# Splits of the late experts' weights: four per row-tile in the merge and three more in the projection, in place of five per tile of the recurrent mixer

## The chip, the cores and the metric

The kernel runs on one core of a Trainium2 chip. The metric is device time in microseconds for one launch. The kernel before takes 1542.94 us, the median of three runs (1539.14 to 1547.66).

## What is computed

One step of a decoder layer on 1024 prompt tokens and 64 sample tokens (8 sequences of 8). The reference, cut to what matters here:

```
proj = x_ext @ w_in                                   # one combined input projection, D = 1024
y_a  = rwkv7_scan(...);  y_b = retention_chunked(...) # the recurrent mixer, in chunks of 128 tokens
mix  = concat(y_a, y_b) @ w_out
h    = LayerNorm(alpha * x + mix)
coarse, fine = h @ router_coarse_w, h @ router_fine_w # top-1 of 4 groups, top-2 of its 4 experts
h    = LayerNorm(alpha * h + sum of two of the 16 experts: (silu(h w1) * (h w3)) w2)
out  = h + RMSNorm(sigmoid(h W_pg) * (p W_pp))        # per-layer embedding
```

The large products run in float16 with float32 operands split in two: hi = float16(64 w) and lo = float16(64 w - hi), and three products hi*hi, hi*lo, lo*hi. So the weights of all 16 experts, float32 in the input `wx`, must be split before the experts run. This is done in chunks of 128 partitions x 1024 columns: 6 chunks per expert, 96 in all (`CHUNKS`). A chunk is loaded (512 KB), ScalarE writes its high half (`split_hi`), VectorE its low half (`split_lo`), and the pair (512 KB) is stored to a DRAM tensor `ws`. The experts read `ws` later, expert by expert. Which stage splits which chunk is what the change alters; the arithmetic is the same.

## The kernel before, in words

The stages follow each other: `project`, `mixer`, `merge`, `route`, `experts`, `finish`. Engines run their own instruction streams in order and wait on semaphores; the order of work is written out by hand. Each stage ends with all engines meeting.

**project.** 72 steps: 8 slices of output columns, 9 row-tiles of 128 rows each. A step is 24 products on TensorE into one of six PSUM banks; VectorE (in the second half VectorE and ScalarE in turn) empties the bank into a staging tile, and SP stores it. Beside this, one chunk per step is split: `pair_hi_at(step)` on ScalarE and `pair_lo_at(step)` on VectorE, each after the emptying of that step's bank. GpSimd's queue loads and stores the chunks through a ring of four buffers (L331 to L340). `EARLY_CHUNKS`, 61, are split here; the first at step `first_step` = 72 - 61 - 3 = 8.

**mixer.** Eight recurrent tiles of 128 tokens and a ninth for the samples. The code is tile 0, a hardware loop of three rounds of two tiles, tile 7, and the sample tile. Within a tile there are transposes (`turn`), Gram products, a triangular inverse by doubling (`level` 1 to 6: TensorE multiplies, ScalarE copies X out of PSUM, GpSimd masks ET, VectorE adds into M and MT), then the state update and the normalisation. The next tile's elementwise work (`f_...`) is woven in between. In tiles 0 to 6 five chunks are split as well (`TILE_CHUNKS` = 5, 35 in all), with two buffers: `raw` lies in the space of `s0T`, `pair` in that of `r0`, the tiles that later hold the sample tokens' initial states. ScalarE itself issues the loads (`fetch`, L1204) and the stores (`put`, L1210) from its own queue. Its high halves stand after `lower_off` (chunks 0 and 1), after `f_loraT` (2 and 3) and at the end of the tile (4); VectorE's low halves stand around `f_mix`, after `f_z`, and in `tail` before `moments_a` (L1489). SP loads `s0T` and `r0` only after all 35 pairs are stored (L722).

**merge.** Nine row-tiles; the last has the 64 sample rows. At the beginning `w_out`, already in SBUF, is split in eight pieces. Then for row-tile t: 48 products of yT with w_out (`mix`, L1904) on TensorE; VectorE adds x (L1980) and normalises (L1773 to L1782, with a power on GpSimd, L1880), which gives h; ScalarE copies h to `h_rows` (L1946) and SP stores that; TensorE transposes h (`turn`, L1913), ScalarE copies that to hs (L1952), TensorE multiplies by the router's weights (`router`, L1920), VectorE adds a bias (`logits_of`, L1971). TensorE's order is mix(t+1), turn(t), router(t). GpSimd loads yT and x for row-tile t+2 after the power of t (L1872, L1876). ScalarE and VectorE split yT of t+2 (`split`: L195 into yh, L200 into yl), ScalarE between the copy of h(t) and the copies to hs(t), VectorE between h(t) and the logits of t; mix(t+2) waits for that. `merge` splits no expert chunks before the change.

A line that belongs to a helper stands for all its users: L195 is `split_hi`, L200 is `split_lo`.

Of the kernel before, what the change touches and what calls it, by code (L numbers as in the profile page):

```python
# [32 lines left out]
F16 = mybir.dt.float16  # L33
# [65 lines left out]
TILE_CHUNKS = 5  # L99
EARLY_CHUNKS = CHUNKS - TILE_CHUNKS * (NT - 1)  # L100
# [384 lines left out]
def mixer(nc, const, arena, proj, fconst, s0T_d, r0_d, yT_d, wkv_p, ret_p, wkv_s, ret_s, w_out, wo_in, wx, ws, sorted_h):  # L485

    signals = []
    with ExitStack() as ctx:
# [75 lines left out]
        raw = [s0T[:].rearrange("p b q d -> p (b q d)")[:, CHUNK * n:CHUNK * n + CHUNK] for n in range(2)]  # L564
        pair = [r0[:].rearrange("p b q d -> p (b q d)")[:, CHUNK * n:CHUNK * n + CHUNK].bitcast(F16).rearrange("p (h c) -> p h c", h=2) for n in range(2)]
# [85 lines left out]
        raw_in = [sig(f"raw_in{n}", 1, 16) for n in range(2)]  # L651
        pair_out = [sig(f"pair_out{n}", 1, 16) for n in range(2)]
        pair_a = sig("pair_a", TILE_CHUNKS)
        pair_d = sig("pair_d", TILE_CHUNKS)
# [32 lines left out]
        def _(sp):  # L687
# [34 lines left out]
            for n in range(2):  # L722
                sp.wait_ge(pair_out[n].sem, 16 * ((TILE_CHUNKS * (NT - 1) - n + 1) // 2))
# [376 lines left out]
        def _(act):  # L1100
# [100 lines left out]
            def fetch(t, u, m):  # L1201

                at = (u + m) % 2
                act.dma_start(raw[at], wx[EARLY_CHUNKS + TILE_CHUNKS * t + m]).then_inc(raw_in[at].sem, 16)  # L1204

            def put(t, u, m):

                act.wait_ge(pair_d.sem, pair_d.at(t, m + 1))
                at = (u + m) % 2
                act.dma_start(ws[EARLY_CHUNKS + TILE_CHUNKS * t + m], pair[at]).then_inc(pair_out[at].sem, 16)  # L1210

            def has_chunks(t):
                return not (isinstance(t, int) and t == NT - 1)

            def renew(t, u):
                if later(t, 1):
                    put(t - 1, 1 - u, TILE_CHUNKS - 1)
                if has_chunks(t):
                    if later(t, 1):
                        fetch(t, u, 0)  # L1220
                    fetch(t, u, 1)

            def swap(t, u, m):
                if has_chunks(t):
                    put(t, u, m)
                    if m + 2 < TILE_CHUNKS:
                        fetch(t, u, m + 2)

            def chunk(t, u, i, m):

                if not has_chunks(t):
                    return
                at, earlier = (u + m) % 2, TILE_CHUNKS * i + (TILE_CHUNKS * u + m) // 2
                if later(t, 1) or m >= 2:
                    act.wait_ge(pair_out[at].sem, 16 * earlier)
                act.wait_ge(raw_in[at].sem, 16 * (earlier + 1))
                split_hi(nc.scalar, pair[at][:, 0], raw[at], W_SCALE).then_inc(pair_a.sem, 1)

# [17 lines left out]
            def start():  # L1256
                yT_a.prime(act)
                fetch(0, 0, 0)
                const.wait(act)
                eye(0)  # L1260
                f_lora(0, 0)
                f_kksq(0)
                f_loraT(0)
                f_z(0, 0)
                f_gate(0, 0)
                f_exp(0, 0)

            def body(t, u, i):
                turn(t)
                renew(t, u)  # L1270
# [5 lines left out]
                chunk(t, u, i, 0)  # L1276
                chunk(t, u, i, 1)
                level(t, 3, lambda: swap(t, u, 0))
                f_lora(t + 1, 1 - u)
                swap(t, u, 1)  # L1280
# [3 lines left out]
                chunk(t, u, i, 2)  # L1284
                chunk(t, u, i, 3)
# [5 lines left out]
                swap(t, u, 2)  # L1291
# [1561 lines left out]
```

## Time and profile before

| | us |
|---|---|
| median of 3 runs | 1542.94 |
| the profiled execution | 1543.43 |
| its span, first to last instruction | 1541.7 |
| TensorE busy | 1300.5 (84%) |
| VectorE busy | 924.8 (60%) |
| ScalarE busy | 470.1 (30%) |
| GpSimd busy | 405.7 (26%) |

The busy time is an average over stages: which engine is scarce changes from stage to stage, so the views below are read by stage and by tile. In a view of busy time a row gives the stretch, its length, then for PE (TensorE), PEld (its weight loads), DVE (VectorE), ACT (ScalarE) and POOL (GpSimd) the busy us with the count of instructions, then the clock that TensorE was granted (1 is full), the busy share of the 16 DMA engines and GB/s. In a timeline a row gives start, duration, engine, line, operation, tiles written <- read, shape, count, and in brackets how long the engine sat idle before it and what ended that.

### The profile page before, as it was taken

What the parts mean: (1) busy time and instruction counts of PE and PEld (TensorE: products, weight loads), DVE (VectorE), ACT (ScalarE), POOL (GpSimd) and SP (SyncE); (2) the same over time, 40 slices, a digit from 0 to 9 for tenths busy, and PEclk for the clock granted to TensorE, in tenths of its full rate; (3) what the DMA queues carried; (4) which work ended last, traced back from release to release, by engine and by line L of the source; (5) the groups of instructions that cost most, each with busy time, mean ns of one, the idle gap of its engine ahead of it and who ended that gap; (6) DMA issues with size and microseconds to landing.
All of it is one profiled execution on the core that took longest, in us unless ns stands there. A gap on an engine that the chain in (4) does not pass through costs nothing. (4 is left out here: it accounts for less than half of the span.)

```text
span 1541.7 us, 31703 instructions
## 1 busy us (share of the span) xinstructions
PE 1300.5 (84%) x12154; PEld 811.5 (53%) x12155; DVE 924.8 (60%) x1534; ACT 470.1 (30%) x801; POOL 405.7 (26%) x455
## 2 busy tenths in 40 slices
PE   6999999958888887888988389950999999977987
PEld 3555566627676666666776145530455555533443
DVE  5466544446898698798896754441333433436775
ACT  3233333323443343333331122210222332322232
POOL 0022222203446346256451111205000000002231
PEclk9999999978988899999996689975999999987999
DMA  9899999979634434434400633338988995332431
GB/s 388 307 372 368 373 342 335 324 280 388 236 112 170 171 111 170 171 111 170 163 16 1 224 115 116 116 123 330 380 334 332 353 362 209 136 147 85 164 113 55
DMA packets 108940, 338.17 MB, mean 219 GB/s; under 512 B 9745, under 2 KB 43153, under 8 KB 106393
## 3 DMA queue, kind: packets, MB, share of 16 engines
q1 hardware_dynamic: 63000, 168.42, 29.4%
q0 software_dynamic: 31136, 114.57, 20.7%
q10 hardware_dynamic: 14688, 53.48, 9.5%
q8 instruction: 92, 1.51, 0.4%
q14 instruction: 24, 0.19, 0.0%
HBM read 203.53 MB, written 132.94 MB: 218 GB/s over the span
## 5 line engine op out<-in xcount | busy, mean ns | idle before, releaser
L317 PE MATMUL pj_ps<-pj_wh,pj_xh 128*128 128x448 f16 (+1 forms) x576 | 196.1, 340 | 14.3 <-DVE pj_wl L200 14.3
L317 PE MATMUL pj_ps<-pj_wh,pj_xl 128*128 128x448 f16 (+1 forms) x576 | 196.1, 340 | 0.0
L317 PE MATMUL pj_ps<-pj_wl,pj_xh 128*128 128x448 f16 (+1 forms) x576 | 196.1, 340 | 0.0
L2298 PE MATMUL ex_ps<-ex_w,ex_xh 128*128 x512 | 154.0, 383 | 2.6 <-issue 1.6
L200 DVE SCALAR_TENSOR_TENSOR pj_xT<-pj_xT 128x1024 f16<-128x1024 f32 x61 | 74.6, 1224 | 77.3 <-ACT pj_xT L195 77.3
L195 ACT ACTIVATE pj_xT<-pj_xT 128x1024 f16<-128x1024 f32 x61 | 64.3, 1054 | 133.3 <-DMA pj_xT<-in_wx 105.6
L1685 POOL TENSOR_TENSOR mx_ET<-mx_L,arena 128x256 f32<-128x256 f32 x80 | 78.9, 1006 | 97.3 <-ACT mx_L L1148 86.7
L2298 PE MATMUL ex_ps<-ex_w,ex_xl 128*128 x256 | 97.8, 382 | 0.0
L880 PE MATMUL mx_ps<-mx_M,mx_ET 64*64 64x64 f32 x1344 | 62.1, 246 | 40.6 <-POOL mx_ET L1685 14.9
L2404 DVE SCALAR_TENSOR_TENSOR ex_th<-ex_th,ex_ps 128x256 f32<-128x256 f32 x32 | 13.5, 420 | 131.2 <-ACT ex_th L2362 131.2
L2604 PE MATMUL fi_gate<-h_rows,fi_hh 128*128 128x512 f16 x288 | 88.8, 391 | 1.4 <-DVE fi_hl L200 1.4
L317 PEld LDWEIGHTS pj_ps<-pj_wh,pj_xh 128*128 128x128 f16 x576 | 56.5, 98 | 59.2 <-issue 14.6
L880 PEld LDWEIGHTS mx_ps<-mx_M,mx_ET 64*64 64x64 f32 x1344 | 54.5, 157 | 55.4 <-issue 54.1
L2298 PEld LDWEIGHTS ex_ps<-ex_w,ex_xh 128*128 128x128 f16 x512 | 50.4, 98 | 57.5 <-issue 5.1
L317 PEld LDWEIGHTS pj_ps<-pj_wh,pj_xl 128*128 128x128 f16 x576 | 56.5, 98 | 45.4 <-issue 0.7
L317 PEld LDWEIGHTS pj_ps<-pj_wl,pj_xh 128*128 128x128 f16 x576 | 56.5, 98 | 45.3 <-issue 0.7
L334 POOL DMA_DIRECT2D pj_xT<-in_wx x61 | 32.4, 532 | 177.1 <-DMA ws<-pj_xT 150.3
L2314 PE MATMUL ex_ps<-arena,ex_hidh 128*128 x256 | 76.1, 379 | 1.2 <-DVE ex_hidl L200 1.2
L897 PE MATMUL mx_ps<-mx_X,mx_MT 64*64 64x64 f32 x1312 | 64.0, 242 | 14.0 <-ACT mx_X L1158 11.4
L424 DVE SCALAR_TENSOR_TENSOR arena<-pj_ps,pj_mus 128x448 f32<-128x448 f32 x72 | 41.5, 618 | 55.2 <-PE pj_ps L317 55.2
L1904 PE MATMUL mg_ps<-mg_woh,mg_yh 128*128 128x512 f16 x144 | 56.6, 393 | 15.2 <-DVE mg_yl L200 15.2
L2281 PE MATMUL ex_ps<-ident,ex_x 128*128 128x128 f32 x256 | 34.1, 277 | 40.1 <-DMA ex_x<-sorted_h 40.1
(447 smaller groups left out, 2909.6 us busy)
## 6 DMA issues: line engine op xcount, KB each, us to landing
ex_w<-ws SPq DMA_DIRECT2D x16, 2048.0 KB, 9.6
pj_xT<-in_wx POOLq DMA_DIRECT2D x61, 512.0 KB, 6.2
ws<-pj_xT POOLq DMA_DIRECT2D x61, 512.0 KB, 6.8
mx_s0T<-in_wx ACTq DMA_DIRECT2D x35, 512.0 KB, 5.2
ws<-mx_r ACTq DMA_DIRECT2D x35, 512.0 KB, 3.9
sorted_h<-mx_zero SPq DMA_DIRECT2D x32, 512.0 KB, 8.6
arena<-ws SPq DMA_DIRECT2D x16, 1024.0 KB, 13.6
ex_x<-sorted_h POOLq DMA_DIRECT2D x32, 512.0 KB, 7.0
```

What stands on the lines that cost most here:

```text
L195: return act.activation(hi, x, ACT.Copy, scale=scale)
L200: return dve.scalar_tensor_tensor(lo, x, scale, hi, ALU.mult, ALU.subtract)
L317: mm = nc.tensor.matmul(bank[b][:, 0:width], x[:, m, k], packed(y, u, mixed)[:, k], start=(k == 0 and n == 0), stop=(k == KD - 1 and n == 2))
L424: nc.vector.scalar_tensor_tensor(stage[b][:, k], bank[b][:, 0:SLICE_M], 1.0 / W_SCALE, mus[:, k, s * SLICE_M:(s + 1) * SLICE_M], ALU.mult, ...
L880: m = mm(B[2 + g][c, h * HALF:(h + 1) * HALF], ET[g][c, h], M[g][c, h], start=True, stop=True)
L897: m = mm(B[4 + g][c, h * HALF:(h + 1) * HALF], MT[g][c, h], X[g][c, h], start=True, stop=True)
L1685: tt(ET[g][:], L[g][:], m, ALU.mult).then_inc(et_g.sem, 1)
L1904: m = nc.tensor.matmul(B[2 * u + half][:], x[u][:, k], w[:, k, 512 * half:512 * half + 512], start=(k == 0 and n == 0), stop=(k == KD - 1 ...
L2281: m = nc.tensor.transpose(B[2 + half][:, q * P:(q + 1) * P], x[w][:, k * P:(k + 1) * P], ident[:])
L2298: m = mm(B[u][:], a[u][:, k], w, start=(k == 0 and n == 0), stop=(k == KD - 1 and n == 2))
L2314: m = mm(B[5 + half][:], a[u][:, f], w, start=(f == 0 and n == 0), stop=(f == NF - 1 and n == 2))
L2604: m = nc.tensor.matmul(bank[:], x[:, k], w[:, k, cols], start=(k == 0 and n == 0), stop=(k == blocks - 1 and n == 2))
```

## The change

`TILE_CHUNKS` goes from 5 to 4 and now counts chunks per row-tile of the merge. Row-tiles 0 to 7 take 4 each, 32; the other 64 are `EARLY_CHUNKS`, three more than before, in the projection, whose first split is at step 5. The mixer has no chunks, no `fetch` and `put` on ScalarE's queue, and SP no longer waits before it loads `s0T` and `r0`. The merge has four `raw` and four `pair` buffers of its own, one for each of the row-tile's chunks. SP issues the four loads for row-tile 0 at the beginning, and after each store of h(t) four times a `put` (which waits for VectorE's low half) and the `fetch` of the same buffer for t+1. ScalarE's four high halves of row-tile t stand ahead of the copy of h(t), each after a wait for the chunk's load and for the buffer's last store; VectorE's four low halves stand after the split of yT(t+2), ahead of the logits.

```diff
@@ -96,8 +96,8 @@
 CHUNK = 1024
 PER_EXPERT = (KD * 2 * FE + FE // P * D) // CHUNK
 CHUNKS = NE * PER_EXPERT
-TILE_CHUNKS = 5
-EARLY_CHUNKS = CHUNKS - TILE_CHUNKS * (NT - 1)
+TILE_CHUNKS = 4
+EARLY_CHUNKS = CHUNKS - TILE_CHUNKS * NT
 C_READY, V2_READY, O_READY = 2, 16, 25
 
 
...
@@ -648,10 +646,6 @@
         yT_p = sig("yT_p", 2)
         yT_out = sig("yT_out", 1, 16, primed=True)
 
-        raw_in = [sig(f"raw_in{n}", 1, 16) for n in range(2)]
-        pair_out = [sig(f"pair_out{n}", 1, 16) for n in range(2)]
-        pair_a = sig("pair_a", TILE_CHUNKS)
-        pair_d = sig("pair_d", TILE_CHUNKS)
         zeroed = sig("zeroed", 1, 16)
         s0T_in = sig("s0T_in", 1, 16)
         rblk_d, vblk_d, ublk_d = (sig(n, 4) for n in ("rblk_d", "vblk_d", "ublk_d"))
@@ -719,8 +713,6 @@
                     load(2 * i + u + 2, u, i + 1)
                     store(2 * i + u)
             load(NT, 0, NT // 2, sample=True)
-            for n in range(2):
-                sp.wait_ge(pair_out[n].sem, 16 * ((TILE_CHUNKS * (NT - 1) - n + 1) // 2))
             sp.dma_start(s0T[:], s0T_d).then_inc(s0T_in.sem, 16)
             sp.dma_start(r0[:], r0_d).then_inc(s0T_in.sem, 16)
             store(NT - 2)
...
@@ -1198,44 +1190,6 @@
                 act.wait_ge(yb_d.sem, yb_d.at(t, 3))
                 fn(sq[:], y[:, 8:16].rearrange("p h d -> p (h d)"), ACT.Square).then_inc(sq_a.sem, 1)
 
-            def fetch(t, u, m):
-
-                at = (u + m) % 2
-                act.dma_start(raw[at], wx[EARLY_CHUNKS + TILE_CHUNKS * t + m]).then_inc(raw_in[at].sem, 16)
-
-            def put(t, u, m):
-
-                act.wait_ge(pair_d.sem, pair_d.at(t, m + 1))
-                at = (u + m) % 2
-                act.dma_start(ws[EARLY_CHUNKS + TILE_CHUNKS * t + m], pair[at]).then_inc(pair_out[at].sem, 16)
-
-            def has_chunks(t):
-                return not (isinstance(t, int) and t == NT - 1)
-
-            def renew(t, u):
-                if later(t, 1):
-                    put(t - 1, 1 - u, TILE_CHUNKS - 1)
-                if has_chunks(t):
-                    if later(t, 1):
-                        fetch(t, u, 0)
-                    fetch(t, u, 1)
-
-            def swap(t, u, m):
-                if has_chunks(t):
-                    put(t, u, m)
-                    if m + 2 < TILE_CHUNKS:
-                        fetch(t, u, m + 2)
-
-            def chunk(t, u, i, m):
-
-                if not has_chunks(t):
-                    return
-                at, earlier = (u + m) % 2, TILE_CHUNKS * i + (TILE_CHUNKS * u + m) // 2
-                if later(t, 1) or m >= 2:
-                    act.wait_ge(pair_out[at].sem, 16 * earlier)
-                act.wait_ge(raw_in[at].sem, 16 * (earlier + 1))
-                split_hi(nc.scalar, pair[at][:, 0], raw[at], W_SCALE).then_inc(pair_a.sem, 1)
-
             def eye(t):
 
                 if later(t, 1):
@@ -1255,7 +1209,6 @@
 
             def start():
                 yT_a.prime(act)
-                fetch(0, 0, 0)
                 const.wait(act)
                 eye(0)
                 f_lora(0, 0)
@@ -1267,32 +1220,23 @@
 
             def body(t, u, i):
                 turn(t)
-                renew(t, u)
                 if later(t, 1):
                     square_a(t - 1)
                 level(t, 1)
                 level(t, 2)
                 lower_off(t)
-                chunk(t, u, i, 0)
-                chunk(t, u, i, 1)
-                level(t, 3, lambda: swap(t, u, 0))
+                level(t, 3)
                 f_lora(t + 1, 1 - u)
-                swap(t, u, 1)
                 f_kksq(t + 1)
                 level(t, 4)
                 f_loraT(t + 1)
-                chunk(t, u, i, 2)
-                chunk(t, u, i, 3)
                 level(t, 5)
                 f_z(t + 1, 1 - u)
                 f_gate(t + 1, 1 - u)
                 level6(t)
                 f_exp(t + 1, 1 - u)
-                swap(t, u, 2)
-                swap(t, u, 3)
                 tail(t, u, P, False)
                 eye(t + 1)
-                chunk(t, u, i, 4)
 
             def end():
                 turn(NT)
...
@@ -1619,9 +1554,7 @@
                     norms1(t - 1)
                 level(t, 2, mc)
                 f_bonus(t, u)
-                chunk(t, u, 0)
                 f_mix(t + 1, 1 - u, i + u)
-                chunk(t, u, 1)
                 level(t, 3, mc)
                 f_lora(t + 1, 1 - u)
                 f_kk1(t + 1, 1 - u)
@@ -1630,8 +1563,6 @@
                     scaled_a(t - 1)
                 level(t, 4, mc)
                 f_z(t + 1)
-                chunk(t, u, 2)
-                chunk(t, u, 3)
                 if later(t, 1):
                     gated_a(t - 1, 1 - u)
                 level(t, 5, mc)
...
@@ -1809,6 +1740,8 @@
         gb = sb("gb", [P, 2 * D + NG + NE])
         yT, x, h, hs = two("yT", [P, KD, P]), two("x", [P, D]), two("h", [P, D]), two("hs", [P, KD, P])
         stats, mv, rs = sb("stats", [P, 12]), sb("mv", [P, 4]), sb("rs", [P, 1])
+        raw = [sb(f"raw{m}", [P, CHUNK]) for m in range(TILE_CHUNKS)]
+        pair = [half_precision(f"pair{m}", [P, 2, CHUNK]) for m in range(TILE_CHUNKS)]
         B = [ctx.enter_context(nc.psum_tensor(f"mg_ps{b}", [P, 512], F32)) for b in range(8)]
 
         half_set = sig("half_set", 1)
@@ -1816,6 +1749,9 @@
         const_in = sig("const_in", 3, 16)
         yT_in = [Signal(nc, soft, f"mg_yT_in{u}", 1, 16) for u in range(2)]
         x_in = [Signal(nc, soft, f"mg_x_in{u}", 1, 16) for u in range(2)]
+        raw_in = [sig(f"raw_in{m}", 1, 16) for m in range(TILE_CHUNKS)]
+        pair_out = [sig(f"pair_out{m}", 1, 16, primed=True) for m in range(TILE_CHUNKS)]
+        pair_hi, pair_lo = sig("pair_hi", TILE_CHUNKS), sig("pair_lo", TILE_CHUNKS)
         wo_hi, wo_lo = sig("wo_hi", 1), sig("wo_lo", 1)
         y_hi, y_lo = sig("y_hi", 1), sig("y_lo", 1)
         mix_p = sig("mix_p", 2)
@@ -1858,9 +1794,27 @@
                 def store(t, u):
                     sp.wait_ge(rows_a.sem, rows_a.at(t))
                     sp.dma_start(h_dram[t], h_rows[:, t]).then_inc(stored.sem, 16)
-                with sp.Fori(0, NT) as t:
+                def fetch(t, m):
+                    sp.dma_start(raw[m][:], wx[EARLY_CHUNKS + TILE_CHUNKS * t + m]).then_inc(raw_in[m].sem, 16)
+
+                def put(t, m):
+                    sp.wait_ge(pair_lo.sem, pair_lo.at(t, m + 1))
+                    sp.dma_start(ws[EARLY_CHUNKS + TILE_CHUNKS * t + m], pair[m][:]).then_inc(pair_out[m].sem, 16)
+
+                for m in range(TILE_CHUNKS):
+                    pair_out[m].prime(sp)
+                    fetch(0, m)
+                with sp.Fori(0, NT - 1) as t:
                     store(t, 0)
+                    for m in range(TILE_CHUNKS):
+                        put(t, m)
+                        fetch(t + 1, m)
+                store(NT - 1, 0)
+                for m in range(TILE_CHUNKS):
+                    put(NT - 1, m)
                 store(NT, 0)
+                for m in range(TILE_CHUNKS):
+                    sp.wait_ge(pair_out[m].sem, pair_out[m].at(NT - 1))
                 sp.wait_ge(stored.sem, 16 * (TILES + 2))
 
             @block.gpsimd
@@ -1941,7 +1895,15 @@
                         act.wait_ge(mix_p.sem, mix_p.at(t - 2))
                     split_hi(nc.scalar, yh[u][:], yT[u][:], 1.0).then_inc(y_hi.sem, 1)
 
+                def chunks(t):
+                    for m in range(TILE_CHUNKS):
+                        act.wait_ge(raw_in[m].sem, raw_in[m].at(t))
+                        act.wait_ge(pair_out[m].sem, pair_out[m].at(t, 0))
+                        split_hi(nc.scalar, pair[m][:, 0], raw[m][:], W_SCALE).then_inc(pair_hi.sem, 1)
+
                 def tile(t, u, i, ahead):
+                    if not (isinstance(t, int) and t == NT):
+                        chunks(t)
                     act.wait_ge(h_d.sem, h_d.at(t))
                     nc.scalar.copy(h_rows[:, t], h[u][:]).then_inc(rows_a.sem, 1)
                     if ahead:
@@ -1965,6 +1927,11 @@
                 def split(t, u):
                     dve.wait_ge(y_hi.sem, y_hi.at(t))
                     split_lo(nc.vector, yl[u][:], yT[u][:], 1.0, yh[u][:]).then_inc(y_lo.sem, 1)
+
+                def chunks(t):
+                    for m in range(TILE_CHUNKS):
+                        dve.wait_ge(pair_hi.sem, pair_hi.at(t, m + 1))
+                        split_lo(nc.vector, pair[m][:, 1], raw[m][:], W_SCALE, pair[m][:, 0]).then_inc(pair_lo.sem, 1)
 
                 def logits_of(t):
                     dve.wait_ge(router_p.sem, router_p.at(t))
@@ -1984,6 +1951,8 @@
                         split(t + 2, u)
                     if isinstance(t, int) and t == NT:
                         logits_of(NT - 1)
+                    else:
+                        chunks(t)
                     if not (isinstance(t, int) and t == NT - 1):
                         logits_of(t)
 
...
```

## Rows read from the trace of the kernel before

**Rows 1.** Busy time by stage: projection, mixer, merge; us and instructions per engine.
```profile
0.00:322.00 322.00, 305.69 (x1728) 169.52 (x1729) 164.26 (x187) 107.23 (x115) 65.24 (x126) 1.00 0.94 346
...
322.00:880.00 558.00, 443.77 (x7690) 357.03 (x7690) 456.20 (x825) 195.26 (x399) 233.30 (x205) 0.87 0.47 165
...
880.00:1030.00 150.00, 126.69 (x648) 69.79 (x648) 70.21 (x108) 36.24 (x44) 23.59 (x28) 0.90 0.28 103
```

**Rows 2.** The same view by tile of the mixer, wsb copy to wsb copy.
```profile
396.50:452.02 55.52, 46.35 (x871) 38.43 (x872) 48.85 (x91) 21.88 (x45) 27.76 (x25) 0.91 0.43 148
...
569.56:624.22 54.66, 46.18 (x879) 38.53 (x880) 49.45 (x91) 22.93 (x46) 27.99 (x25) 0.94 0.45 158
...
686.36:741.30 54.94, 47.20 (x879) 38.81 (x880) 49.55 (x91) 23.04 (x47) 28.46 (x25) 0.94 0.45 157
...
741.30:793.63 52.33, 45.06 (x879) 37.58 (x880) 45.39 (x87) 19.01 (x43) 27.72 (x25) 0.97 0.29 102
```

**Rows 3.** Instructions on the raw tile of the mixer (count, ns min/median/max).
```profile
L200 DVE SCALAR_TENSOR_TENSOR mx_r<-mx_s0T,mx_r x35: 1205/1218/2056, 367.4 to 748.0; 128x1024 f16<-128x1024 f32 x35
```

**Rows 4.** Timeline of VectorE in tiles 1 and 7 (start, us, instruction, idle before).
```profile
464.49 1.95 DVE L1407 TENSOR_TENSOR mx_G<-mx_ps,arena 128x384 f32<-128x384 f32 x4 [1.61 <-PE mx_ps L856]
...
781.49 0.29 DVE L1438 TENSOR_TENSOR mx_MT<-mx_ps,mx_MT 128x128 f32<-128x128 f32 x1 [0.56 <-PE mx_ps L901]
```

**Rows 5.** Busy time of six row-tiles of the merge.
```profile
914.32:1000.96 86.64, 81.64 (x439) 44.98 (x437) 40.84 (x66) 19.81 (x26) 15.62 (x18) 0.98 0.29 106
```

**Rows 6.** Timeline of the merge, VectorE and GpSimd.
```profile
913.09 1.23 DVE L200 SCALAR_TENSOR_TENSOR mg_yl<-mg_yT,mg_yh 128x1024 f16<-128x1024 f32 x1 [3.82 <-ACT mg_yh L195]
...
961.53 0.18 DVE L1971 TENSOR_TENSOR logits<-mg_ps,mg_gb 128x20 f32 x1 [2.61 <-PE mg_ps L1920]
...
962.13 1.28 DVE L1980 SCALAR_TENSOR_TENSOR mg_h<-mg_x,mg_ps 128x512 f32<-128x512 f32 x2 [0.42 <-issue]
...
966.74 0.57 POOL L1872 DMA_DIRECT2D mg_yT<-yT_d  x1
...
999.73 1.23 DVE L200 SCALAR_TENSOR_TENSOR mg_yl<-mg_yT,mg_yh 128x1024 f16<-128x1024 f32 x1 [3.91 <-ACT mg_yh L195]
```

**Rows 7.** Timeline of the merge, ScalarE.
```profile
970.65 1.06 ACT L195 ACTIVATE mg_yh<-mg_yT 128x1024 f16<-128x1024 f32 x1 [1.38 <-DMA mg_yT<-yT_d]
...
981.92 1.05 ACT L1946 COPY h_rows<-mg_h 128x1024 f32 x1 [8.62 <-DVE mg_h L1782]
...
1015.94 1.07 ACT L1952 COPY mg_hs<-mg_ps 128x512 f32<-128x512 f32 x2 [5.29 <-PE mg_ps L1913]
```

**Rows 8.** Timeline of the mixer's beginning, VectorE and ScalarE.
```profile
331.59 2.02 DVE L1320 TENSOR_TENSOR mx_sh<-mx_sh,mx_past 128x1792 f32<-128x1792 f32 x1 [7.13 <-DMA mx_past<-proj]
...
377.38 1.06 ACT L195 ACTIVATE mx_r<-mx_s0T 128x1024 f16<-128x1024 f32 x1 [2.44 <-DMA mx_s0T<-in_wx]
```

**Rows 9.** Busy time of two stretches of the projection (last: DMA share, GB/s).
```profile
40.00:80.00 40.00, 40.00 (x214) 20.68 (x212) 19.39 (x27) 8.13 (x9) 4.43 (x9) 1.00 0.84 306
...
80.00:120.00 40.00, 40.00 (x213) 20.71 (x212) 24.70 (x31) 12.77 (x13) 9.48 (x19) 1.00 1.01 376
```

**Rows 10.** Waits of TensorE up to 335 us (total, times, longest).
```profile
PE pj_ps L317 <- DVE pj_wl L200: 14.3, 1, 14.3
```

**Rows 11.** Timeline of the merge's beginning: splits back to back.
```profile
890.27 3.88 ACT L195 ACTIVATE mg_woh<-arena 128x1024 f16<-128x1024 f32 x4
...
891.54 4.62 DVE L200 SCALAR_TENSOR_TENSOR mg_wol<-arena,mg_woh 128x1024 f16<-128x1024 f32 x4
```

**Rows 12.** DMA issues by line (count, KB each, median us to landing).
```profile
ws<-mx_r ACTq DMA_DIRECT2D x35, 512.0 KB, 3.9
```

**Rows 13.** The page, 40 slices of the span.
```profile
GB/s 388 307 372 368 373 342 335 324 280 388 236 112 170 171 111 170 171 111 170 163 16 1 224 115 116 116 123 330 380 334 332 353 362 209 136 147 85 164 113 55
```

**Rows 14.** Timeline of TensorE in the merge.
```profile
933.23 0.63 PE L1904 MATMUL mg_ps<-mg_woh,mg_yh 128*128 128x512 f16 x1
...
933.66 0.63 PE L1904 MATMUL mg_ps<-mg_wol,mg_yh 128*128 128x512 f16 x1
```

More of the change, by code:

```diff
@@ L482, in wait, with mixer @@
         eng.wait_ge(self.loaded, 6 * 16)
-def mixer(nc, const, arena, proj, fconst, s0T_d, r0_d, yT_d, wkv_p, ret_p, wkv_s, ret_s, w_out, wo_in, wx, ws, sorted_h):
+def mixer(nc, const, arena, proj, fconst, s0T_d, r0_d, yT_d, wkv_p, ret_p, wkv_s, ret_s, w_out, wo_in, sorted_h):
     signals = []
@@ L563, in mixer @@
         r0 = sb("r0", [P, DB, 2, NV])
-        raw = [s0T[:].rearrange("p b q d -> p (b q d)")[:, CHUNK * n:CHUNK * n + CHUNK] for n in range(2)]
-        pair = [r0[:].rearrange("p b q d -> p (b q d)")[:, CHUNK * n:CHUNK * n + CHUNK].bitcast(F16).rearrange("p (h c) -> p h c", h=2) for n in range(2)]
         zero = sb("zero", [P, 256])
@@ L1488, in tail @@
                 tt(S[:], S[:], over(em[u][:, :, 1], NA), ALU.mult).then_inc(state_d.sem, 1)
-                chunk(t, u, 4)
                 moments_a(t, u, False)
@@ L1584, in u_sum @@
                     tt(st, st, over(em[0][:, j], NA), ALU.mult).then_inc(unew_d.sem, 1)
-            def chunk(t, u, m):
-                if isinstance(t, int) and t == NT - 1:
-                    return
-                at = (u + m) % 2
-                dve.wait_ge(pair_a.sem, pair_a.at(t, m + 1))
-                split_lo(nc.vector, pair[at][:, 1], raw[at], W_SCALE, pair[at][:, 0]).then_inc(pair_d.sem, 1)
             def start():
@@ L1782, in normalize, with merge @@
     dve.scalar_tensor_tensor(out, out, rs, b, ALU.mult, ALU.add).then_inc(s.sem, 1)
-def merge(nc, soft, x_rows, shift_p, shift_s, yT_d, wo, wo_in, w_router, vec2, ident_d, ident, halves, h_rows, h_dram, logits, rc, rconst, rc_in):
+def merge(nc, soft, x_rows, shift_p, shift_s, yT_d, wo, wo_in, w_router, vec2, ident_d, ident, halves, h_rows, h_dram, logits, rc, rconst, rc_in, wx, ws):
     pieces = 4
@@ L2770, in program @@
                     lambda sp: const.load(sp, a["vecs"], a["w_lora"], a["w_gate"], a["mconst"], a["ident"]))
-            mixer(nc, const, arena, proj, a["fconst"], a["s0T"], a["r0"], yT_d, o["wkv_p"], o["ret_p"], o["wkv_s"], o["ret_s"], a["w_out"], wo_in, a["wx"], ws, sorted_h)
+            mixer(nc, const, arena, proj, a["fconst"], a["s0T"], a["r0"], yT_d, o["wkv_p"], o["ret_p"], o["wkv_s"], o["ret_s"], a["w_out"], wo_in, sorted_h)
         h_dram = nc.dram_tensor("h_dram", (TILES, P, D), F32, kind="Internal").ap()
@@ L2783, in program @@
             rc_in = Signal(nc, soft, "rc_in", 1, 16)
-            merge(nc, soft, a["x_rows"], o["shift_p"], o["shift_s"], yT_d, arena.w_out(), wo_in, a["w_router"], a["vec2"], a["ident"], ident, halves, h_rows, h_dram, logits, rc, a["rconst"], rc_in)
+            merge(nc, soft, a["x_rows"], o["shift_p"], o["shift_s"], yT_d, arena.w_out(), wo_in, a["w_router"], a["vec2"], a["ident"], ident, halves, h_rows, h_dram, logits, rc, a["rconst"], rc_in, a["wx"], ws)
             const = FinishConstants(nc, soft, ctx, h_rows)
```

## The prediction, made before the changed kernel ran

> **What bounds the kernel now.** I read the busy time by stage first [rows 1]. In the projection TensorE is busy for 305.7 of 322 us, so it is the bound there. In the recurrent mixer VectorE is busy for 456.2 of 558 us and no engine is full: a chain between engines sets the pace. In the merge, 150 us, TensorE is busy for 126.7 us while VectorE has 70.2 and ScalarE 36.2. So the splits leave a stage where VectorE is scarce and enter one where it has room. The question is what else they need there.
>
> Second, the mixer by tile [rows 2]. The stretches run from one tile's copy of wsb to the next. Four straight tiles take 54.7 to 55.5 us, 55.1 in the mean (the first, the fastest and the last are shown); the two at the back edge of the loop are longer and are left out of that mean. The last stretch, tile 7, issues no split of its own and takes 52.3 us; VectorE runs 87 instructions there instead of 91. So the trace holds four splits fewer as a ready-made experiment: 2.8 us for 4 x 1.22 us of VectorE work [rows 3]. Not all returns, because TensorE is late in places: in tile 7 the fifth level waits 0.56 us at a time for L901 and its like, and the Gram products wait 1.6 us for L856 even with the fifth split ahead of them [rows 4].
>
> Third, the merge. From the end of one row-tile's VectorE split of y to the end of the split six row-tiles later, 914.32 to 1000.96, are 86.6 us, 14.44 per row-tile; TensorE is busy for 81.6 of them and the DMA engines for 29% [rows 5]. ScalarE idles 8.6 us before the copy of h, and VectorE 3.8 to 3.9 us before the split and 2.6 before the logits [rows 6, 7].
>
> **The change part by part.** Sums are against the profiled execution's own 1543.4 us (span 1541.7), 0.5 us above the median 1542.9.
>
> *Removed from the mixer: 35 splits on each of ScalarE and VectorE, 35 loads and 35 stores on ScalarE's queue.* Tiles 1 to 6: 2.8 us each, 16.7 us. The fifth split of a tile I cost at nothing: VectorE does it while TensorE runs transposes and Gram products, and VectorE afterwards waits for L856 anyway [rows 4]. Tile 0 has no reading of its own; ScalarE waits there for raw data, 2.4 us the first time [rows 8], and four splits go; I take 4 us, between 0 and 9. At the mixer's start the first chunk's load no longer shares the engines with the rows that VectorE waits 7.1 us for [rows 8]: 0.52 MB at 376 GB/s [rows 9] is at most 1.4 us, I take 1. Together -21.7 us. Ends: -14 (the fastest straight tile, 54.7, against 52.3, and nothing at tile 0 and the start), or none if TensorE takes over; at the other end all 35 x 1.22 = -42.7. I take the value from tile 7, the row nearest to the changed loop. The initial states can now be loaded earlier, but nothing waits for them then: 0.
>
> *Added to the projection: three chunks, three loads and stores on GpSimd's queue, first split at step 5 instead of 8; the last stays at step 68.* 3 x 2 x 0.524 = 3.1 MB are 8.4 us of the DMA engines. TensorE's only wait for a product of this stage is at the beginning, 14.3 us [rows 10]. From 40 to 80 us, where the new chunks begin, the engines are 84% busy, which leaves 6.4 us [rows 9]; the banks between TensorE and VectorE hide the rest. I take 0; the ends are 0 and +8.4. What is queued behind a late chunk on VectorE is the emptying of banks, for which TensorE would then wait.
>
> *Added to the merge: per row-tile four high halves on ScalarE, ahead of the copy of h, four low halves on VectorE, behind the split of y, and on SP four stores and four loads, all with one buffer per chunk.* The engine time is small: 4 x 0.97 us on ScalarE fits into its 8.6 us, and 4 x 1.16 us on VectorE fill the 2.6 us before the logits and part of the 3.9 before the next split [rows 6, 7, 11]. The wait is what counts. A chunk's next load may start only when VectorE has finished its low half; ScalarE's next high half waits for that load and for the store; and behind it on ScalarE, in order, stand the copy of h, the split of y for two row-tiles on, and the copies that the router needs. That split is what VectorE's next low halves stand behind. So there is a loop, from the end of one VectorE split of y to the next:
> - first low half, 1.2 us [rows 11];
> - fixed part of a transfer: 3.9 us for a 512 KB store [rows 12] less 0.524 MB / 376 GB/s = 1.4, so 2.5;
> - eight transfers, 4.19 MB at 376 GB/s [rows 9]: 11.15;
> - part of the next yT and x loads. the low halves end 4.7 us after the split, the logits take 0.2, and GpSimd issues the load of yT 4.6 us after h begins (962.13 to 966.74) [rows 6]. That is 9.5 us after the split, while the eight still run. They are 1.05 MB, 2.8 us; I take half, 1.4;
> - last high half on ScalarE, 1.0; copy of h, 1.0; split of y on ScalarE, 1.0; on VectorE, 1.2 [rows 6, 7, 11].
>
> Sum 20.5 us, against 14.44: +6.0 per round, six rounds, +36. At the end, row-tile 7 has no load of yT beside it: 1.2 + 2.5 + 11.15 + 1.0 + 1.0 + 1.07 = 17.9 us from the last split to the end of the hs copies, against 1017.01 - 1000.96 = 16.05 now [rows 7]: +1.9. At the start 2.1 MB of first loads (5.6 us) run beside the first yT; I take +1, ends 0 and 5.6. The last four stores have over 10 us of row-tile 8 as cover. Merge: +39. Least, without shared loads, at the 388 GB/s of the busiest slice of the page [rows 13]: 18.7 per round, +27; or nothing, if the loop does not bind. Most, with the loads counted in full: 21.9 per round and 5.6 at the start, +52.
>
> The Trainium skill, "DMA: Bandwidth & Descriptors", section "Bandwidth", holds that transfers between HBM and SBUF are bound near 358 GB/s per core; rows 9 show 376 over 40 us, so the measurement decides; by the page the loop would be 0.55 us longer and the merge 3 more.
>
> The same page, section "Queues, rings and completion order", says that each DMA engine takes turns between queues packet by packet. No row of before shows yT beside a full SP queue; by that rule the loads would count in full, 21.9 per round, and the sum would be 8 us higher.
>
> **Sum:** -21.7 + 0 + 39 = +17.3: 1560.7 in the profiled execution, 1560 as a median.
>
> **The rivals.**
> *The loop is hidden and the merge stays bound by TensorE.* Then the kernel is faster: 1543.4 - 21.7 + 2 = 1524. It decides where the last load lands: 4.2 us of ScalarE and VectorE work follow it, so it must land within 10.2 us of the split, and 4.19 MB in the 6.5 us that are left is 645 GB/s. For it: the DMA engines are 29% busy in the merge. Against it: no slice moves over 388 GB/s [rows 13].
> *The mixer returns every split.* 35 x 1.22 + 1 = 43.7 us off, 39 on: 1539. For it: VectorE is busy for 49.5 of 55 us in a tile. Against it: tile 7.
> *The mixer returns little,* TensorE's chain taking over once VectorE is out of the way: -3 + 39, 1579. For it: the waits in rows 4. Against it: again tile 7, measured with that chain in place.
> *TensorE falls to its lower clock in the merge.* With a loop of 20.5 us it idles for about 6. Within the merge there is a stretch where matmuls follow each other at 0.43 us (933.23, 933.66) [rows 14]; 48 of these are 20.5 us, and with the transposes, the router at half pace and the copies 27.5 us per round: +78 instead of +36, 1603. Against it: a round has idle time to absorb some slow microseconds, and that stretch ended in under 4 us.
> *The projection does not hide the three chunks:* 1569.
>
> **How the numbers follow.** About 0.5% (7.7 us) is what a measurement of this kernel can tell from no change. Chances: my loop, 1545 to 1575, 0.57; mixer returns little 0.12; mixer returns all 0.12; lower clock 0.08; loop hidden 0.07; projection 0.04. Faster by over 7.7 us: the hidden loop and a small part of "returns all", 0.09. Within: the rest of that and the lowest edge of mine, 0.17. Slower: 0.74. The range 1538 to 1583 leaves out the hidden loop, the lower clock and a sliver of "returns all", about 0.18; the likeliest case's own range is 1545 to 1575.
>
> **What would show it.** In the changed profile: straight mixer tiles near 52.3 us; the merge longer by some 39 us, rounds of 19 to 22 us; ScalarE's high halves idle before them for DMA, the copy of h late and no longer released by VectorE; DMA share in the merge above 0.7; TensorE idle for 5 us or more per round. The prediction is wrong if the rounds stay under 16 us, if the tiles don't come below 54, or if TensorE stalls in the projection after its first 30 us.

## The result, and the profile after

The changed kernel takes 1557.73 us (median of 4 runs, 1553.69 to 1567.12) against 1542.55 (4 runs) before: a ratio of 1.010, 95% interval 1.0069 to 1.0131, so 15 us slower. The prediction was 1560, range 1538 to 1583. Its profiled execution has a span of 1556.8 us.

By stages, from the first load of one to the first load of the next, the two profiled executions differ by -17.6 us in the mixer (540.5 against 558.1), +33.7 in the merge (182.5 against 148.8) and -1.0 in what follows. The busy time of the changed kernel by stage (stretch, length; PE, PEld, DVE, ACT, POOL busy with counts; granted clock, DMA share, GB/s), to be held against [rows 1]:

```profile
0.00:322.00 322.00, 305.70 (x1728) 169.46 (x1729) 167.90 (x190) 110.40 (x118) 68.43 (x132) 1.00 0.97 356
322.00:863.50 541.50, 436.59 (x7690) 352.92 (x7690) 412.59 (x790) 160.43 (x364) 227.99 (x206) 0.88 0.29 102
863.50:1046.03 182.53, 139.04 (x648) 77.07 (x648) 105.53 (x139) 67.46 (x76) 23.61 (x28) 0.83 0.71 268
```

TensorE does the same 305.7 us of work in the projection although the DMA engines went from 94% to 97%. In the 182.5 us of the merge TensorE idles 43 us (23 of 150 before), VectorE 77, ScalarE 115 and GpSimd 159, and the DMA share is 0.71: nothing there is full, so it is a chain that sets the pace.

Six row-tiles of the merge, from the end of one y split on VectorE to the end of that six later, are the answer to [rows 5]:

```profile
896.99:1015.83 118.84, 93.80 (x441) 52.29 (x439) 67.02 (x92) 43.53 (x50) 15.63 (x18) 0.86 0.77 289
```

That is 19.8 us per row-tile against 14.44; the six rounds are 21.3, 20.3, 18.4, 20.0, 20.5 and 18.4. One of them on VectorE and ScalarE, with SP's first and last issue (start, us, instruction, idle before and what ended it):

```profile
917.07 1.23 DVE L200 SCALAR_TENSOR_TENSOR mg_yl<-mg_yT,mg_yh 128x1024 f16<-128x1024 f32 x1 [9.48 <-ACT mg_yh L195]
918.22 4.62 DVE L200 SCALAR_TENSOR_TENSOR mg_pair<-mg_raw,mg_pair 128x1024 f16<-128x1024 f32 x4
919.61 0.34 SPq L1802 DMA_DIRECT2D ws<-mg_pair  x1
...
924.64 0.69 SPq L1798 DMA_DIRECT2D mg_raw<-in_wx  x1
925.01 1.06 ACT L195 ACTIVATE mg_pair<-mg_raw 128x1024 f16<-128x1024 f32 x1 [7.02 <-DMA mg_raw<-in_wx]
...
928.26 1.06 ACT L195 ACTIVATE mg_pair<-mg_raw 128x1024 f16<-128x1024 f32 x1 [2.19 <-DMA mg_raw<-in_wx]
930.74 1.06 ACT L195 ACTIVATE mg_pair<-mg_raw 128x1024 f16<-128x1024 f32 x1 [1.42 <-DMA mg_raw<-in_wx]
934.37 1.06 ACT L195 ACTIVATE mg_pair<-mg_raw 128x1024 f16<-128x1024 f32 x1 [2.58 <-DMA mg_raw<-in_wx]
935.34 1.03 ACT L1908 COPY h_rows<-mg_h 128x1024 f32 x1
936.27 1.05 ACT L195 ACTIVATE mg_yh<-mg_yT 128x1024 f16<-128x1024 f32 x1
...
937.35 1.23 DVE L200 SCALAR_TENSOR_TENSOR mg_yl<-mg_yT,mg_yh 128x1024 f16<-128x1024 f32 x1 [8.54 <-ACT mg_yh L195]
```

Read it as a loop. The y split ends at 918.30, the first low half about 1.1 us later; its store and the reload follow on SP; the last of the four raw chunks lands at 934.37; then high half, copy of h, high and low half of y stand behind each other until 938.58. The DMA engines show the same from their side (two slices of 2 us in this round; share and GB/s are last):

```profile
930.30:932.30 2.00, 2.00 (x11) 0.92 (x10) 0.00 (x0) 1.06 (x1) 0.00 (x0) 1.00 1.03 420
934.30:936.30 2.00, 0.65 (x6) 0.41 (x4) 0.00 (x0) 1.93 (x3) 0.00 (x0) 1.00 0.05 18
```

They run full at 420 GB/s while VectorE and GpSimd do nothing and ScalarE does one high half, and all but stand still, at 18 GB/s, while ScalarE does the last high half, the copy and the split of y.

The mixer, against [rows 2], with the stretch over the back edge of the loop (606.41) and the sample tile with the end of the mixer (last two):

```profile
554.89:606.41 51.52, 46.33 (x879) 38.82 (x880) 43.14 (x86) 17.95 (x42) 27.22 (x25) 0.93 0.18 67
606.41:667.62 61.21, 46.22 (x879) 38.65 (x880) 44.10 (x86) 17.96 (x41) 27.23 (x25) 0.92 0.16 57
719.12:771.29 52.17, 44.99 (x879) 37.38 (x880) 42.96 (x86) 17.95 (x41) 27.65 (x25) 0.97 0.27 81
771.29:826.27 54.98, 44.42 (x687) 36.30 (x688) 38.52 (x70) 10.82 (x24) 10.98 (x11) 0.79 0.03 11
826.27:863.50 37.23, 25.11 (x112) 14.66 (x112) 24.67 (x42) 5.28 (x9) 5.74 (x5) 0.50 0.56 205
```

The same stretches of the kernel before, back edge, sample tile and end:

```profile
624.22:686.36 62.14, 48.63 (x879) 40.37 (x880) 49.72 (x91) 22.85 (x47) 28.39 (x25) 0.89 0.41 141
793.63:845.75 52.12, 44.04 (x687) 35.46 (x688) 35.73 (x66) 10.82 (x24) 10.95 (x11) 0.77 0.03 12
845.75:881.12 35.37, 17.30 (x112) 8.34 (x112) 28.86 (x46) 5.17 (x9) 6.40 (x5) 0.67 0.59 215
```

A straight tile returns about 3.2 us on the mean of four, a tile over the back edge 0.7 and 0.9, and the last two stretches take back 4.7 us: the same 112 products at the end keep TensorE busy for 25.1 us at a granted clock of 0.50 (1.2 GHz), where they took 17.3 at 0.67.

The -17.6 us of the mixer come from one profile of each kernel. The same mixer code stands in ten of the profiles of this document, and takes 540.5 to 552.0 us there, 546.7 on the mean, against 558.1 and 557.7 in the two kernels with splits in it. So the profile shown has the largest gain of the ten.

### The profile page after: what moved, and what is told of

It is laid out like the page before. It is cut to its first block and busy times, and to the rows that moved or that the text cites. A ratio compares the mean times of both kernels' runs of the same rounds, so it can differ in the third digit from the quotient of the medians.

```text
span 1556.8 us, 31680 instructions
## 1 busy us (share of the span) xinstructions
PE 1303.4 (84%) x12154; PEld 814.2 (52%) x12155; DVE 920.4 (59%) x1534; ACT 469.5 (30%) x801; POOL 403.6 (26%) x461
## 5 line engine op out<-in xcount | busy, mean ns | idle before, releaser
L200 DVE SCALAR_TENSOR_TENSOR pj_xT<-pj_xT 128x1024 f16<-128x1024 f32 x64 | 78.4, 1224 | 73.9 <-ACT pj_xT L195 73.8
L195 ACT ACTIVATE pj_xT<-pj_xT 128x1024 f16<-128x1024 f32 x64 | 67.5, 1054 | 130.2 <-DMA pj_xT<-in_wx 97.5
L1616 POOL TENSOR_TENSOR mx_ET<-mx_L,arena 128x256 f32<-128x256 f32 x80 | 74.3, 947 | 102.3 <-ACT mx_L L1140 93.6
L872 PE MATMUL mx_ps<-mx_M,mx_ET 64*64 64x64 f32 x1344 | 54.5, 229 | 31.5 <-POOL mx_ET L1616 15.7
L1150 ACT COPY mx_X<-mx_ps 128x256 f32<-128x256 f32 x84 | 30.3, 371 | 146.2 <-PE mx_ps L872 144.3
L872 PEld LDWEIGHTS mx_ps<-mx_M,mx_ET 64*64 64x64 f32 x1344 | 47.9, 141 | 46.8 <-issue 44.7
## 6 DMA issues: line engine op xcount, KB each, us to landing
arena<-ws SPq DMA_DIRECT2D x16, 1024.0 KB, 14.1
```

The costliest lines, as they stand in the source:

```text
L195: return act.activation(hi, x, ACT.Copy, scale=scale)
L200: return dve.scalar_tensor_tensor(lo, x, scale, hi, ALU.mult, ALU.subtract)
L872: m = mm(B[2 + g][c, h * HALF:(h + 1) * HALF], ET[g][c, h], M[g][c, h], start=True, stop=True)
L1616: tt(ET[g][:], L[g][:], m, ALU.mult).then_inc(et_g.sem, 1)
```

## The experiments

The theory after the result is that a loop through the one set of raw buffers makes the round. The rivals are that the DMA engines have no more to give, that the splits' engine time counts, and that part of the loss lies outside the merge.

**No chunks in the merge.** ScalarE's and VectorE's `chunks` and SP's `fetch` and `put` are taken out.

```diff
-                    if not (isinstance(t, int) and t == NT):
-                        chunks(t)
                     act.wait_ge(h_d.sem, h_d.at(t))
```

> The changed kernel without its 32 chunks in the merge (no loads, splits or stores there; the experts 10 to 15 read the halves of experts 0 to 5 again, so the weight traffic later stays the same). Theory A (all of the loss is in the merge's chunks, and the mixer gives back what the two traces show, 17.6 us): 1557.7 - 33.7 = 1524 us, rounds of the merge back at 14.4 us. Theory B (part of the loss has another place, such as the new layout or the lower TensorE clock at the end of the mixer spreading into the merge): above 1530, with rounds above 15 us. The stretch from the last tile's wsb copy to the merge is read again for the clock: 1.2 GHz there in the changed kernel, partly 2.4 before; if the level comes from the mixer's new timing, it is there again.

Measured: 1528.64 us against 1545.7 for the kernel before, 0.989 (0.9856 to 0.9928). The time lies between the two theories, the rounds are those of theory A: the merge is 148.8 us again, to the tenth that of before, with rounds of 14.4. So all that the merge lost is its chunks'. The mixer returns 14.1 us in this profile and not 17.6, which is 3.5 of the 4.6 us above theory A's 1524. The sample tile and the end took 52.1 and 35.3 us here, as before the change: the low clock there is not a fixed part of the new mixer.

**Another order.** High halves behind the copies to hs, low halves behind the logits, so that nothing of the next round stands behind a load.

```diff
                     act.wait_ge(router_p.sem, router_p.at(t, 0))
...
+                    if not (isinstance(t, int) and t == NT):
+                        chunks(t)
```

> The changed kernel with only the order within the merge altered: ScalarE's four high halves stand behind the copies to hs of the same row-tile, VectorE's low halves behind the logits. Nothing that the next round needs then stands behind the last load. Theory A (the loop through one set of buffers and ScalarE's order makes the round): the 4.2 us of work behind the last load leave the loop, and rounds fall from 19.8 to about 15.5 to 16.5 us, near the 15.3 us that 5.77 MB take at 376 GB/s; 1557.7 - 8 x 3.8 = 1527 to 1535 us. Theory B (the DMA engines are simply full in the merge, latency and shared loads included, so order does not matter): rounds stay at 19 to 20 us, 1555 to 1560.

Measured: 1587.05 us, 1.026 (1.0219 to 1.0309), rounds of 21.8 to 23.9. Both theories missed it: ScalarE no longer waited for raw data at all, and yet the round was longer. One round of it:

```profile
953.85 0.18 DVE L1938 TENSOR_TENSOR logits<-mg_ps,mg_gb 128x20 f32 x1 [3.44 <-PE mg_ps L1874]
953.98 4.63 DVE L200 SCALAR_TENSOR_TENSOR mg_pair<-mg_raw,mg_pair 128x1024 f16<-128x1024 f32 x4
...
961.64 1.53 POOL L1834 TENSOR_TENSOR mg_rs<-mg_mv,halves 128x1 f32<-128x1 f32 x1 [19.17 <-DVE mg_mv L1709]
963.13 0.57 POOL L1826 DMA_DIRECT2D mg_yT<-yT_d  x1
...
969.97 1.06 ACT L195 ACTIVATE mg_yh<-mg_yT 128x1024 f16<-128x1024 f32 x1 [4.22 <-DMA mg_yT<-yT_d]
```

It is a second loop. GpSimd issues the load of the next yT only behind the power; the power needs h; h stands behind the low halves on VectorE, which here even wait for the router; and the next y split waits for yT.

**Two sets of buffers**, in the changed kernel's own order; loads are issued two row-tiles ahead. The second set of pairs lies in the space of w_out, which is split by then.

```diff
-        raw = [sb(f"raw{m}", [P, CHUNK]) for m in range(TILE_CHUNKS)]
+        raw = [[sb(f"raw{u}{m}", [P, CHUNK]) for m in range(TILE_CHUNKS)] for u in range(2)]
...
+                [wo[:, m].bitcast(F16).rearrange("p (h c) -> p h c", h=2) for m in range(TILE_CHUNKS)]]
```

> The changed kernel with two sets of raw and pair buffers in the merge (the second pairs in the space of w_out, which is dead by then), so that loads are issued two row-tiles ahead; the order on ScalarE and VectorE stays. Theory A (the wait for the one set of buffers makes the round): ScalarE hardly waits for raw data, rounds of 15.3 to 16 us, bound by the bytes; 1557.7 - 8 x 4 = 1525 to 1533 us. Theory B (the bytes themselves at the rate that the merge reaches, 300 GB/s, make the round): 5.77 MB / 0.30 = 19.2 us, no change, 1553 to 1558.

Measured: 1556.87 us, 1.007 (1.0042 to 1.0100), rounds of 18.0 to 19.1. Taken alone this looks like theory B. The profile says otherwise; no high half waits for a load any more, but the split of y does:

```profile
945.65 4.62 DVE L200 SCALAR_TENSOR_TENSOR mg_pair<-mg_raw,mg_pair 128x1024 f16<-128x1024 f32 x4
...
953.40 1.53 POOL L1839 TENSOR_TENSOR mg_rs<-mg_mv,halves 128x1 f32<-128x1 f32 x1 [15.65 <-DVE mg_mv L1709]
954.89 0.57 POOL L1831 DMA_DIRECT2D mg_yT<-yT_d  x1
...
961.43 1.06 ACT L195 ACTIVATE mg_yh<-mg_yT 128x1024 f16<-128x1024 f32 x1 [3.94 <-DMA mg_yT<-yT_d]
```

From the split's end at 945.74 over 4.6 us of low halves, h, power, 6.5 us from issue to data, and the next split to 963.74: 18.0 us.

**No transfers for the splits.** SP signals where it would load and store.

```diff
-                    sp.dma_start(ws[EARLY_CHUNKS + TILE_CHUNKS * t + m], pair[m][:]).then_inc(pair_out[m].sem, 16)
+                    sp.sem_inc(pair_out[m].sem, 16)
-                        fetch(t + 1, m)
+                        sp.sem_inc(raw_in[m].sem, 16)
```

> The changed kernel with all high and low halves in the merge but no transfers for them after the first four loads: SP signals at once what the loads and stores would have signalled, the splits work on the first four chunks again and again, and the experts 10 to 15 read the halves of experts 0 to 5. Theory A (engine time of the splits is hidden, only transfers count): rounds of 14.4 to 15 us, 1524 to 1529 us. Theory B (the splits' 4.2 us on ScalarE and 4.7 us on VectorE in the chain from h to the next split take part of the loss): rounds of 16 us or more, above 1536.

Measured: 1538.36 us, 0.995 (0.9919 to 0.9975), rounds of 15.3 to 15.6, the merge 7.4 us longer than without chunks. The rounds lie between the two theories, the time in theory B's range. So the splits' engine time counts for about 1 us per round, and again by the yT loop: the split waits 1.3 us for yT, which now lands 3.9 us after its issue instead of 6.5.

**Both loops taken away, each alone, and the order once more.** The load of yT goes ahead of the power on GpSimd's queue, waiting only for the split that frees its buffer:

```diff
-                        power(2 * i + u)
-                        load(2 * i + u + 2, u)
+                        load_y(2 * i + u + 2, u)
+                        power(2 * i + u)
+                        load_x(2 * i + u + 2, u)
```

In the kernel with two sets of buffers: 

> The kernel with two sets of raw and pair buffers, and in addition GpSimd issues the load of yT for row-tile t+2 before the power of row-tile t instead of behind it (it waits only for the split of yT of row-tile t, which leaves the buffer free). Theory A, formed after the two-sets run: there are two loops beside each other. One is the reload of the raw buffers, which two sets take away. The other goes from VectorE's y split over its four low halves (4.6 us), h, the power, GpSimd's issue of yT, its landing in 6.7 us beside the other transfers, to the next y split; it alone is 18.2 us. With both gone the bytes bound the round: 5.77 MB at 376 GB/s are 15.3 us, so 15.3 to 16.5 us, and 1529 + 8 x (0.9 to 2.1) = 1536 to 1546 us. Theory B (the engines of the DMA are as good as full at the 320 GB/s that the two-sets run reached): rounds stay at 18 us, 1553 to 1558.

In the changed kernel: 

> The changed kernel with only the load of yT issued before the power; one set of buffers and the order on ScalarE stay. Theory A (the loop over the one set of raw buffers made the round in the changed kernel, the yT loop lay just below it): rounds of 18.5 to 20 us, 1552 to 1560. Theory B (the yT loop made the round in the changed kernel too): rounds of 16 to 17 us, about 1540.

In the kernel with the altered order: 

> The kernel with the altered order (high halves behind hs, low halves behind the logits) and in addition the load of yT issued before the power. The altered order alone gave 21.9 us per round, because it put the low halves behind the wait for the router, in the yT loop. Theory A (that loop was all): the next bound is VectorE's own chain from logits to logits, low halves 4.6 + h and normalising 6.2 + copy of h and y split on ScalarE 2.1 + hs 1.0 + router and logits 2.2 = 16.1 us; rounds of 15.5 to 17 us, 1536 to 1547. Theory B (one set of buffers binds again, with loads behind the low halves): rounds of 18 us or more, above 1552.

Measured: 1531.31 us, 0.991 (0.9866 to 0.9952); 1562.18, 1.012 (1.0082 to 1.0148); 1543.75, 1.001 (0.9977 to 1.0035). The first lies below theory A's range, in time and in rounds; the second has the rounds of theory A and a time 2 us above its range; the third is as theory A. Mean us per row-tile over six rounds, as above:

| | yT behind the power | yT ahead of it |
|---|---|---|
| one set of buffers | 19.8 (changed kernel) | 19.2 |
| two sets | 18.4 | 14.45 |
| other order, one set | 22.4 | 16.8 |

Either cure alone brings 0.6 or 1.4 us per round, both together 5.4. The six rounds with both, and those of the kernel without chunks:

```profile
905.49:992.17 86.68, 82.10 (x440) 45.00 (x438) 67.40 (x91) 41.20 (x48) 15.07 (x17) 0.98 0.99 386
```
```profile
900.26:986.62 86.36, 81.74 (x440) 45.03 (x438) 40.85 (x66) 19.43 (x25) 15.62 (x18) 0.98 0.29 107
```

The same work on TensorE in the same time, with the DMA engines at 99% in the one and 29% in the other. Theory A of the first of the three had the bytes as the next bound, 15.3 us; the rounds take 14.45, since the engines move 386 GB/s over the whole stretch, 33.5 MB or 5.6 MB per round. With the order altered and yT early, one set of buffers is enough to take the raw loop away: ScalarE's high halves wait 2.0 us for raw data between 909 and 1010 us, against 66.7 in the changed kernel with yT early. The rounds are 15.9 to 16.9 us after a first of 19.4; that fits the 16.1 us worked out for VectorE's own chain from logits to logits.

**The mixer's fifth split.** The kernel before, four chunks per tile in the first four places.

```diff
-                chunk(t, u, i, 4)
-                chunk(t, u, 4)
```

> The kernel before without the fifth split of each mixer tile: four chunks per tile in the first four places, 64 in the projection as in the changed kernel, and the last four chunks left out (expert 15 reads the halves of expert 0). Theory A of the prediction (the fifth split costs nothing, the four cost what the tiles return): straight tiles stay at 55.1 us, the time stays within 2 us of before. Theory B (the five cost alike, 3.2 us per straight tile by the two traces): straight tiles at 54.5 us, 0.6 less, and 2 to 4 us off the time. The tiles at the back edge of the loop tell whether a split there costs anything: the two traces say 0.8 us for five.

Measured: 1549.55 us, 1.0035 (1.002 to 1.005): not faster. In the profile three straight tiles are 54.6, 54.5 and 54.4 us, of 55.3, 54.7 and 54.9 before, and that of tile 1 is unchanged at 55.6. So the fifth split costs 0 to 0.7 us in a straight tile, about what theory B says on the mean of three. None of it reaches the time: the two tiles over the back edge are 64.5 and 62.7 us, of 62.2 and 62.1 before, 2.8 us longer with one split less, and the mixer as a whole takes 557.7 us, of 558.1. Why they grew is not shown. Why the time rose by 5 us stays open; the profiled execution alone does not show it, its span being 1539.7.

**In more rounds**, with both loops gone, and without chunks in the merge (the two kernels above, unchanged):

> The kernel with two sets of buffers and the early load of yT once more, in more rounds and on one chip with the kernel without merge chunks. Theory A (with both loops gone the 32 chunks are wholly hidden in the merge, as its 148.5 us against 148.8 say): within 0.3% of the kernel without chunks, 0.987 to 0.993 of before. Theory B (something of them is left, in the store at the end or in the transfers of the route): 0.4% or more above the kernel without chunks, 0.993 to 1.0.

> The kernel without the merge's 32 chunks once more, in more rounds (experts 10 to 15 read the halves of experts 0 to 5). It measures what mixer and projection give back. Theory of the prediction: 21.7 us, a ratio of 0.986. Theory from the profiles (straight tiles 3.2 us each, tiles at the loop's back edge 0.9, the first tile 1 on the mean, and 4.7 us lost again where TensorE runs at 1.2 GHz in the sample tile): 11 to 17 us, a ratio of 0.989 to 0.993.

Measured: 1534.06 us, 0.9929 (0.9906 to 0.9952), and 1528.84, 0.9911 (0.9879 to 0.9944). The second agrees with the smaller mixer gain that the profiles say. The first is 0.34% above it, between the two theories, and does not decide between them. The merge stage is 147.8 us in one and 147.7 in the other, so the 32 chunks are hidden in it; the intervals overlap, and a remainder of a few us elsewhere is not excluded. The kernel with both loops gone is the version that beats both kernels: 11 us below the one before, 26 below the changed one by their ratios.

## Why the prediction was right, and where it was off

**The verdict and the mechanism held.** The loop that the prediction wrote down is in the trace link by link. In the round from 918.30 to 938.58 its parts are: first low half 1.1 (predicted 1.2); from there to the last raw chunk 15.0 (2.5 + 11.15 + 1.4 = 15.05); four operations behind that 4.2 (4.2). 20.3 against 20.5. Of the signs it named, TensorE's idle time came out smaller, (118.8 - 93.8) / 6 = 4.2 us per round and not 5, and two rounds lie below its 19 to 22; the DMA share, 0.77, is above its 0.7.

**Its terms compensated each other, and that was luck.** In the sum the merge was put 5.3 us too high (+39 against +33.7) and the mixer's return 4.1 us too high (21.7 against 17.6), so that +17.3 came close to the measured +15. Within the loop it is the same. The DMA engines moved 418 to 424 GB/s in the merge's full slices, not 376 as in [rows 9], so eight transfers are 10.0 us and not 11.15. In the four longer rounds nearly all bytes of yT and x had passed when the last raw chunk landed (in the round shown the engines are down to 18 GB/s then), so their 1.05 MB count in full, 2.5 us and not 1.4. In the two rounds of 18.4 us they count for less: the last raw chunk of the round that ends at 956.94 has landed by 952.74, and the engines still move 373 GB/s there (share and GB/s are last):

```profile
952.58:954.58 2.00, 2.00 (x14) 1.31 (x13) 0.00 (x0) 1.84 (x2) 0.00 (x0) 1.00 0.93 373
```

At 420 GB/s the sum is 20.4 with them and 17.9 without. The mean of 19.8 gave +32.2 for six rounds instead of +36; the tail +1.2 (1.9 predicted), the start +0.3 (1).

The Trainium skill, "DMA: Bandwidth & Descriptors", section "Bandwidth", names 358 GB/s per core as what binds transfers between HBM and SBUF, and beside it a measurement of 425 GB/s with the other core idle. The prediction weighed the first; with one core running, the 418 to 424 GB/s of the trace's full slices come near the second.

The same page of the Trainium skill, section "Queues, rings and completion order", has each engine take turns between queues packet by packet, by which the prediction worked out loads that count in full. The trace agrees in the four longer rounds; in the round of 18.4 us shown the last raw load, issued 2.8 us ahead of yT, landed 1.3 us ahead of it.

**What the prediction did not have** is the second loop, through yT. It named the links (GpSimd issues yT behind the power, the low halves stand ahead of h), but used them only to place the load in time. It would hardly have changed the number, since the raw loop is the longer one, 19.2 us with the yT loop cut against 18.4 with the raw loop cut; but it decides what a cure brings. The rival that the loop is hidden was priced at 1524 us and asked for 645 GB/s; both cures together reach 1531 to 1534 without that, since two sets take the reload out of the path.

**The mixer term was mis-sized:** -21.7 against -17.6 in this profile and, by the runs without chunks in the merge, about -14 (0.9911) and -17 (0.9892, whose interval still reaches 21.7). Three steps of it failed. "Tiles 1 to 6: 2.8 us each" took all tiles alike; straight ones returned 3.2, those over the back edge 0.7 and 0.9. There TensorE idles for 3.5 and 4.4 us with nothing that the profile shows to wait for, where it idled for 3.5 and 1.9 before. VectorE waits for it, and a shorter VectorE only waits longer, 9.7 us in the changed kernel and 6.1 before. What holds TensorE there stays open. The changed kernel's rows come first, then those of before:

```profile
616.65 0.65 PE L784 MATMUL mx_ps<-mx_ident,mx_e 128*128 128x128 f32 x4 [3.51 <-issue]
622.09 1.01 PE L784 MATMUL mx_ps<-mx_ident,mx_e 128*128 128x128 f32 x4 [4.36 <-issue]
625.16 0.78 DVE L1346 COPY_PREDICATED mx_M<-arena,mx_ps 128x256 f32<-128x256 uint32 x2 [9.71 <-PE mx_ps L818]
```
```profile
634.45 0.65 PE L792 MATMUL mx_ps<-mx_ident,mx_e 128*128 128x128 f32 x4 [3.49 <-issue]
637.47 1.01 PE L792 MATMUL mx_ps<-mx_ident,mx_e 128*128 128x128 f32 x4 [1.94 <-issue]
640.54 0.78 DVE L1402 COPY_PREDICATED mx_M<-arena,mx_ps 128x256 f32<-128x256 uint32 x2 [6.14 <-PE mx_ps L826]
```

The 4 us taken for tile 0 have no support: from the mixer's start to its first wsb copy are 65.9 to 76.4 us in the ten executions with this mixer, 72.1 on the mean, and 73.4 and 71.1 in two with splits in it. And the end of the mixer has no term in the sum; that was wrong in eight of ten profiles, where the sample tile and the end took 3.8 to 4.8 us more than the 87.5 of before, at the lower clock.

**The other steps.** The projection hid its three chunks: TensorE was busy for 40.0 of 40 us in each stretch from 40 to 280 us, although DMA from 40 to 80 rose from 84% to 101%. The mixer's first load comes at 323.0 us, of 323.1 before; in three of the ten profiles it comes 2.7 to 4.6 us later, and why stays open. TensorE did fall to its lower clock in part of the merge, 0.86 on the mean of six rounds, but in time that it would have idled: in the round shown it is through with its products and transposes at 934.95 and then waits for the copy to hs. So the rival had no effect that this round shows.

```profile
938.40 2.76 PE L1874 MATMUL mg_ps<-mg_wr,mg_hs 128*128 128x20 f32 x16 [3.46 <-ACT mg_hs L1914]
```

## What to carry to other kernels

Before moving work into a stage with idle engines, list every loop from one iteration's output to the next one's input, with queue positions and single buffers in it. Where two loops lie close together, curing one shows almost nothing, and looks like a full resource; only both at once tell. A load that waits in program order behind something it does not need is the cheapest of such links to cut.

A tile average hides where returns are nil: a stretch in which the other engine stalls anyway gives back a third or less.

## What the runs showed of the hardware

Loads and stores of 512 KB, mixed over SP's and GpSimd's queues, ran at 386 GB/s over 86.7 us beside a TensorE busy for 82 of them, and at up to 424 in slices of 2 us, without any loss of TensorE's rate: its 440 products took 82.1 us, against 81.7 with the DMA engines at 29%.

The end of tile 0 and of the mixer run at different granted clocks in different executions of the same mixer: the last 17 us of tile 0 at 1.00 in four profiles and 0.55 to 0.70 in the others, the end of the mixer at 0.50 in eight of ten and 0.67 in two. With it goes the time: from the mixer's start to its first wsb copy are 65.9 to 68.5 us in the four and 73.1 to 76.4 in the others, and the whole mixer spreads over 11.5 us, three quarters of what the change itself costs. Whether the clock is the cause is not shown for tile 0. So a stage's gain has to be read from several executions.
